# Sample values in four equal streams, NSA values woven among the keys, and RoPE by a lane shuffle

**Profiler page.** How to read it: one execution, slowest core, us unless ns; L and a number is a source line. 1 busy time by engine, 2 the same in 40 slices (tenths; PEclk the granted TensorE clock), 3 DMA queues, 4 the chain that set the end, 5 groups by cost and what they waited for, 6 DMA issues and landing times.

```text
span 2654.7 us, 43260 instructions
## 1 busy us (share of the span) xinstructions
PE 2432.7 (92%) x13319; PEld 1916.0 (72%) x13319; DVE 944.7 (36%) x1929; ACT 527.6 (20%) x1338; POOL 653.5 (25%) x588
## 2 busy tenths in 40 slices
PE   7998788778999999999999988877799999999997
PEld 5887444445888788888888764444468888888886
DVE  4106565321233532323231356652123254223423
ACT  1013222223222111110001232232322221111100
POOL 0000122121223434433300002212113243334331
PEclk9999898788999999999999998988899999999999
DMA  4444444172321323312335334434522213222220
GB/s 147 179 111 121 120 123 137 40 220 74 96 91 69 96 64 95 96 45 87 108 114 151 103 107 122 135 93 137 154 85 74 95 64 95 79 81 86 66 88 33
DMA packets 268843, 270.93 MB, mean 102 GB/s; under 512 B 29210, under 2 KB 228114, under 8 KB 268354
## 3 DMA queue, kind: packets, MB, share of 16 engines
q1 hardware_dynamic: 235186, 243.26, 29.4%
q10 hardware_dynamic: 33424, 24.79, 3.1%
HBM read 258.38 MB, written 17.97 MB: 104 GB/s over the span
## 4 chain that ended last, share of the span: by engine, by line
PE 82%; DVE 7%; issue 4%; ACT 2%; DMA 1%; SPq 1%; ACTq 1%; POOL 1%; DVEq 0%; POOLq 0%
PE ps L1125 35%; PE ps L1251 9%; PE ps L643 6%; PE ps L722 5%; PE ps L723 5%; PE ps L835 2%; PE ps L883 2%; PE ps L1020 2%; PE ps L791 2%; PE ps L944 2%; PE ps L678 1%; PE ps L677 1%; PE ps L729 1%; DVE arena L1828 1%; PE ps L904 1%
## 5 line engine op out<-in xcount | busy, mean ns | idle before, releaser
L1125 PE MATMUL ps<-hT,ring 128*128 128x260 f32 x1344 | 306.6, 386 | 5.6 <-DVE hT L1748 5.6
L1125 PEld LDWEIGHTS ps<-hT,ring 128*128 128x128 f32 x1344 | 257.3, 192 | 46.3 <-DVE hT L1748 6.5
L1638 POOL TENSOR_SCALAR ring<-ring,rr,gnat 128x31 f32<-128x31 f32 (+2 forms) x192 | 101.0, 535 | 501.6 <-DVE rr L1876 258.9
L1125 PE MATMUL ps<-hT,units 128*128 128x260 f32 x928 | 213.2, 382 | 0.0
L1125 PEld LDWEIGHTS ps<-hT,units 128*128 128x128 f32 x928 | 176.3, 190 | 27.1
L722 PE MATMUL ps<-hT,ring 128*128 128x260 f32 x640 | 192.6, 382 | 0.0
L723 PE MATMUL ps<-hT,ring 128*128 128x260 f32 x640 | 192.5, 382 | 0.0
L643 PE MATMUL ps<-cst,ring 128*128 128x128 f32 (+1 forms) x704 | 132.4, 305 | 60.1 <-POOL ring L1638 22.6
L643 PEld LDWEIGHTS ps<-cst,ring 128*128 128x128 f32 (+1 forms) x704 | 82.0, 148 | 111.9 <-issue 54.7
L1125 PE MATMUL ps<-arena,units 128*128 128x260 f32 x704 | 158.1, 383 | 0.4 <-DVE arena L2127 0.4
L1125 PEld LDWEIGHTS ps<-arena,units 128*128 128x128 f32 x704 | 133.6, 190 | 21.6 <-issue 1.2
(11 more groups left out here) (343 smaller groups left out, 4399.9 us busy)
## 6 DMA issues: line engine op xcount, KB each, us to landing
ring<-in_w_in SPq DMA_DIRECT2D x22, 2048.0 KB, 7.9
units<-in_cache_fox_kv SPq DMA_DIRECT2D x192, 128.0 KB, 2.3
ring<-in_w_ffn_gate SPq DMA_DIRECT2D x22, 1024.0 KB, 5.2
ring<-in_w_ffn_up SPq DMA_DIRECT2D x22, 1024.0 KB, 7.7
ring<-in_w_ffn_down SPq DMA_DIRECT2D x16, 1408.0 KB, 6.4
units<-in_cache_sb_kv SPq DMA_DIRECT2D x112, 128.0 KB, 2.2
units<-in_cache_nsa_cmp_kv SPq DMA_DIRECT2D x96, 128.0 KB, 2.7
units<-in_cache_nsa_sel_kv SPq DMA_DIRECT2D x192, 64.0 KB, 2.0
```

The source lines that it names most:

```text
L1125: last = mm(ps[:, bank, 0:H2], w[:, k, :], a[:, k, :], start=first and k == 0, stop=True, skip_group_check=True)
L1638: last = nc.gpsimd.tensor_scalar(p, p, one, gnat[:, i, c:c + 1], ALU.mult, ALU.mult)
```

**Old kernel.**

- median of 3 runs: 2655.43 us (2650.64 to 2660.32)
- profiled execution, its own time: 2656.45 us
- its span in the trace: 2654.7 us
- TensorE (PE) busy: 2432.7 us, 92%
- VectorE (DVE) busy: 944.7 us, 36%
- ScalarE (ACT) busy: 527.6 us, 20%
- GpSimd (POOL) busy: 653.5 us, 25%
- chain that ended last, share on PE: 82%
- mean granted TensorE clock: 0.954

**Computes.**

```python
def rope(x, pos):
    ...
    xr = x[..., :ROT_DIM].astype(jnp.float32)
    x1, x2 = xr[..., :half], xr[..., half:]
    rot = jnp.concatenate([x1 * cos - x2 * sin, x2 * cos + x1 * sin], axis=-1)
    return jnp.concatenate([rot.astype(x.dtype), x[..., ROT_DIM:]], axis=-1)
...
def nsa_attend(q, pos_q, gates, ck, cv, kvb, k_win, v_win, pos_win):
    ...
    o_c = jnp.einsum('bghtn,bngd->btghd', p_c, cv.astype(jnp.float32))      # compressed
    ...
    o_s = jnp.einsum('bghtk,bgtkd->btghd', p_s, v_s.astype(jnp.float32))    # selected blocks
    ...
    o_w = jnp.einsum('bghts,bsgd->btghd', p_w, v_win.astype(jnp.float32))   # sliding window
    ...
def stick_breaking(q, k, v, pos_q, pos_k):
    ...
    o = jnp.einsum('bhts,bshd->bthd', w, v.astype(jnp.float32))
    ...
def forgetting_attn(q, k, v, cum_q, cum_k, pos_q, pos_k):
    ...
    o = jnp.einsum('bhts,bshd->bthd', p, v.astype(jnp.float32))
    ...
```

**Change tried.** The rotation matrix and its products go; VectorE swaps the partner lanes with a stream shuffle instead, and the sign sits in the sine table. `value_s` now takes one sample's forgetting and stick-breaking values in four streams (each branch in two halves of the pages), two pages of each stream per call. The selected and window values move to `value_n`, four calls per layer, each for two samples, ahead of the value phase among the key steps, with units loaded in that order; they have an accumulator of their own. The cutoff between the key and the value phase goes from item 41 to item 37. The diff, without the renamings of constants and semaphore counts:

```diff
--- before.py
+++ after.py
@@ -47,8 +47,8 @@
 NATK = tuple(t for t in NAT if t not in NATV)
 
 CONST, _c = {}, 0
-for _n, _w in (("ident", P), ("rot", P), ("upper", P), ("ones", 7 * P), ("later", P), ("nupper", P),
-               ("nones", P), ("cos", T), ("sin", T), ("group", 64), ("row8", 8), ("row4", 8), ("mine", 8),
+for _n, _w in (("ident", P), ("upper", P), ("ones", 7 * P), ("later", P), ("nupper", P),
+               ("nones", P), ("cos", T), ("sin", T), ("group", 64), ("row8", 8), ("row4", 8), ("mine", 8), ("pick", 32),
                ("blk", NBLK - 2), ("fold", 28), ("cmp01", TT * 32),
                ("mcausal", P), ("mstrict", P), ("mcmp", TT * 32), ("onehot", 4 * P)):
     CONST[_n] = (_c, _w)
@@ -66,16 +66,16 @@
 
 UNITS = ([("cmp", b, h) for b in range(NS) for h in range(2)] + [("selk", b + 4 * i, 0) for b in range(4) for i in range(2)]
          + [("wink", b + 4 * i, 0) for b in range(4) for i in range(2)]
-         + [(k, b, h) for b in range(NS) for h in range(2) for k in ("fxk", "sbk")]
-         + [u for b in range(NS) for u in [("selv", b, 0)] + [(k, b, h) for h in range(2) for k in ("fxv", "sbv")] + [("winv", b, 0)]])
+         + [u for b in range(NS) for u in [(k, b, h) for h in range(2) for k in ("fxk", "sbk")]
+            + ([("selv", 2 * b - 6, 0), ("selv", 2 * b - 5, 0), ("winv", b - 3, 0)] if 3 <= b < 7 else [])]
+         + [(k, b, h) for b in range(NS) for h in range(2) for k in ("fxv", "sbv")])
 NU = len(UNITS)
 USLOTS, OWN_SLOTS = 8, 6
-NKU = UNITS.index(("selv", 0, 0))
 KSTEPS = {"cmp": 2, "selk": 2, "wink": 1, "fxk": 2, "sbk": 2}
 UT = (4, 5, 6, 7, 12, 13, 14, 15)
 NMG, NOUT = 6, 2
 NG = 2 * (NMG + NOUT) + NF
-ACT_CHAIN, DVE_CHAIN = 12, 88
+ACT_CHAIN, DVE_CHAIN = 12, 95
 PAIRS = [("nsa", t) for t in range(4)] + [("fox", 0), ("fox", 1)]
 
 SOFT = [(p, br) for p in range(4) for br in ("cmp", "sel", "win")] + [(4, "fox"), (5, "fox")]
@@ -145,6 +145,8 @@
             dec += [("turn_s", TURN_OF[("p_cmp",), 0]), ("turn_s", TURN_OF[("p_sel",), 0])]
         if i == WIN_END + 5:
             dec += [("turn_s", TURN_OF[("p_win",), 0])]
+        if i in range(WIN_END + 9, WIN_END + 16, 2):
+            dec.append(("value_n", (i - WIN_END - 9) // 2))
         early = 1 if i == WIN_END + 1 else len(turns) // 2
         dec += [("turn_s", TURN_OF[u, j]) for u, j, s in turns[:early]]
         if i:
@@ -170,7 +172,7 @@
         parts += [("stick", hd), ("sp", hd), ("behind", hd), ("stick_v", hd)]
 
 
-    cutoff = parts.index(("turn", 41, 0))
+    cutoff = parts.index(("turn", 37, 0))
     plan = []
     for a, b in ((parts[:cutoff], dec), (parts[cutoff:], val)):
         k = 0
@@ -208,12 +210,15 @@
 
 
 def u_dmas(u):
-    return {"cmp": 4, "selk": 8, "selv": 8, "wink": 1, "winv": 1}.get(u[0], 4)
+    return {"cmp": 4, "selk": 8, "selv": 8, "wink": 1, "winv": 2}.get(u[0], 4)
 
 
 def proj_bank(i):
 
     return 2 * ((i + (i > WINV)) % 2)
+
+
+PARTNER = [c + 8 if c < 8 else c - 8 if c < 16 else c for c in range(32)]
 
 
 def layer_counts():
...
@@ -686,15 +691,6 @@
                 last.then_inc(sems["cum_ps"], 1)
 
             def project(l):
-                def post(i):
-                    pe.wait_ge(sems["proj_ev"], at(pe, "proj_ev", l, i + 1))
-                    if i in ROPE:
-                        r = ROPE.index(i)
-                        if r >= 1:
-                            pe.wait_ge(sems["rope_done"], at(pe, "rope_done", l, r))
-                        mm(ps[:, 4, 0:H2], rot, PT[:, i, 0:H2], start=True, stop=True)
-                        mm(ps[:, 5, 0:H2], rot, PT[:, i, H2:T], start=True, stop=True).then_inc(sems["rot_ps"], 1)
-
                 def nat(i):
                     if i not in NAT:
                         return
...
@@ -745,11 +740,9 @@
                         for t in range(TT):
                             mm(ps[:, 5, 264 + 28 * t:292 + 28 * t], gateT[:, t * P:(t + 1) * P], C("fold"), start=True, stop=True)
                         mm(ps[0:NS, 4, 264:292], gateT[:, SEQ:T], C("fold"), start=True, stop=True).then_inc(sems["gate_ps"], 1)
-                    if i >= 1:
-                        post(i - 1)
                     if i >= 2:
                         nat(i - 2)
-                post(NT - 1)
+                pe.wait_ge(sems["proj_ev"], at(pe, "proj_ev", l, NT))
                 cumulate(l)
                 nat(NT - 2)
                 nat(NT - 1)
@@ -1048,6 +1041,7 @@
             def zs(l, part):
 
                 if part == 1:
+                    pe.wait_ge(sems["acc_n"], at(pe, "acc_n", l, 1))
                     pe.wait_ge(sems["s_ev"], at(pe, "s_ev", l, 4))
                     apart(pe)
                     for j in range(NPG):
@@ -1060,12 +1054,27 @@
                         last = mm(ps[:, 5, 0:(NPG - k) * 32], C("nones"), zsp[:, k * 32:256], start=False, stop=True, skip_group_check=True)
                     last.then_inc(sems["zc_ps"], 1)
 
-            def value_s(l, b, h):
+            def value_n(l, n):
+
+                if n == 0:
+                    pe.wait_ge(sems["kt_ev"], at(pe, "kt_ev", l, CMPT + TURN_OF[("p_win",), 0] + 1))
+                sel = [unit_in(pe, l, ("selv", 2 * n + i, 0)).rearrange("p (j c) -> p j c", j=8) for i in range(2)]
+                win = unit_in(pe, l, ("winv", n, 0)).rearrange("p (i j c) -> p i j c", i=2, j=4)
+                half_b = slice(32 * (n // 2), 32 * (n // 2) + 32)
+                for j in range(6):
+                    for s in range(4):
+                        to = ps[32 * s:32 * (s + 1), 7, n * P:(n + 1) * P]
+                        k = 4 * (s % 2) + j if j < 4 else 2 * (s % 2) + j - 4
+                        p, v = (PTs[:, k, half_b], sel[s // 2][:, k, :]) if j < 4 else (PTw[:, k, half_b], win[:, s // 2, k, :])
+                        last = mm(to, p, v, start=n == 0 and j == 0, stop=True, skip_group_check=True)
+                last.then_inc(sems["v_nsa"], 1)
+
+            def value_s(l, b, part):
 
 
 
                 sk = dict(stop=True, skip_group_check=True)
-                if (b, h) == (0, 0):
+                if (b, part) == (0, 0):
                     pe.wait_ge(sems["kt_ev"], at(pe, "kt_ev", l, CMPT + len(TURNS)))
                     pe.wait_ge(sems["z_w"], at(pe, "z_w", l, 1))
                     mm(ps[:, 6, 0:64], vnew[:, 0, :], DM[:, 0:64], start=True, **sk)
@@ -1075,23 +1084,18 @@
                     for f in range(2):
                         mm(ps[:, 6, 64 + f * 16:64 + (f + 1) * 16], vnew[:, 4 + f, :],
                            DM[:, 128:160].rearrange("a (b h) -> a b h", h=4)[:, :, 2 * f:2 * f + 2], start=False, **sk)
-                nsa = ("winv", b, 0) if h else ("selv", b, 0)
-                sn = unit_in(pe, l, nsa).rearrange("p (j c) -> p j c", j=8)
-                sf = unit_in(pe, l, ("fxv", b, h)).rearrange("p (j c) -> p j c", j=4)
-                sb_ = unit_in(pe, l, ("sbv", b, h)).rearrange("p (j c) -> p j c", j=4)
+                cached = [unit_in(pe, l, (k, b, h)).rearrange("p (j c) -> p j c", j=4) for k in ("fxv", "sbv") for h in range(2)]
                 bank = ps[:, 4 + 3 * (b % 2), :]
-                if h == 0 and b >= 2:
+                if part == 0 and b >= 2:
                     pe.wait_ge(sems["acc_up"], at(pe, "acc_up", l, b - 1))
-                half_b = slice(32 * (b // 4), 32 * (b // 4) + 32)
-                pn, rows, each = (PTw, slice(32, 64), 1) if h else (PTs, slice(0, 32), 2)
-                for j in range(4):
-                    fox = mm(bank[64:96, 0:256], PTf[:, 4 * h + j, :], sf[:, j, :], start=h == 0 and j == 0, **sk)
-                    stick = mm(bank[96:128, 0:256], zw[:, 4 * h + j, :], sb_[:, j, :], start=h == 0 and j == 0, **sk)
-                    for i in range(each * j, each * (j + 1)):
-                        sel = mm(bank[rows, 0:P], pn[:, i, half_b], sn[:, i, :], start=i == 0, **sk)
-                fox.then_inc(sems["v_fox"], 1)
-                stick.then_inc(sems["v_sb"], 1)
-                sel.then_inc(sems["v_sel"], 1)
+                for j in (2 * part, 2 * part + 1):
+                    for s in range(4):
+                        p = (PTf, zw)[s // 2][:, 4 * (s % 2) + j, :]
+                        last = mm(bank[32 * s:32 * (s + 1), 0:256], p, cached[s][:, j, :], start=j == 0, **sk)
+                        if j == 3 and s == 1:
+                            last.then_inc(sems["v_fox"], 1)
+                if part:
+                    last.then_inc(sems["v_sb"], 1)
 
             def attend(l):
                 pe.wait_ge(sems["cum_ev"], at(pe, "cum_ev", l, 1))
@@ -1101,17 +1105,16 @@
                 pe.wait_ge(sems["cum_parts"], at(pe, "cum_parts", l, 1))
                 for part in PLAN:
                     {"scores": scores, "turn": turn, "values": values, "stick": stick, "behind": behind, "stick_v": stick_v,
-                     "sc": sc, "turn_s": turn_s, "score_s": score_s, "news": news, "zs": zs, "value_s": value_s, "so": so, "up": up}.get(
```

(86 more changed lines are left out.)

**Outcome.** Run time went up by 2.3%.

| | before | after |
|---|---|---|
| median | 2653.03 us (4 runs) | 2719.77 us (2707.1 to 2722.8, 4 runs) |
| ratio, 95% interval | 1 | 1.0232 (1.0193 to 1.0272) |
| profiled execution: span | 2654.7 us | 2721.0 us |
| granted TensorE clock, mean | 0.954 | 0.932 |

The change made the kernel slower: 2.3% by the ratio, and 67 us between the two medians, where 21 us less had been forecast.

What follows compares the result with a forecast made beforehand. TensorE was taken to bound the kernel at both places touched, to different degrees. Rotation -12 us, values -8 us and tighter weaving of prompt items -1 us summed to -21 us, giving 2634 us, range 2617 to 2652.

Steps and rivals of the forecast that it cites:

- NSA comes back as eight calls of twelve passes of 128 columns: Selected and window values, moved out of the value calls: 10.5 us of TensorE at half a pass each, 21 us at a whole one.
- The strongest rival: Values used four slots at a time; each sample of both layers waits about 2 us: 32 us, about 2666 us; slower 0.06.
- The cutoff: Prompt items woven tighter with the keys: -1 us, as the items' chain only moves.
- The rotation: Projection: 56 TensorE passes of 260 columns go, -12 us; VectorE's added operation per tile, about 0.7 us, stays off the path.
- The four streams: Value calls fall from eight passes to four, 56 to 28 us; net of moved products -7 to -17 us, counted as -8.

**Why the prediction was wrong.**

It forecast 2634 us (2617 to 2652) and faster; the kernel took 2719.8 us. Point by point:

- **The main cause: SyncE's issue queue, which the sum did not have.** The selected values of a sample are eight separate pages, so moving them among the keys put 64 more issues per layer, beside the windows, into the one queue that loads the keys. From one issue to the next it took 0.6 to 0.7 us for 64 KB, 128 KB or 512 KB alike. The queue's round for a sample grew from 15.1 to 26.7 us, TensorE waited for cache units that it had not waited for before, and the key phase (from the sample's first scores to its last forget-log product) went from 198 to 226 us in layer 1 and from 196 to 227 us in layer 2, although four prompt items had left it. In the kernel before with the cutoff at item 37, so without these four items, and nothing else changed, it took 183.5 and 180.1 us; the growth from there, 43 and 47 us, is about that of four rounds of the queue. With the selected values of a sample loaded by one transfer instead of eight (the same bytes in the same slots, but pages in another order, so other values) the kernel took 2657.3 us, 62 us less. The other way round, the kernel before with the key loads of four samples merely split in two, 64 issues more per layer and not a byte more, took 2743.1 us, 88 us more. So neither the bandwidth nor the slots but the issues made most of the loss.
- **A late unit cost twice.** In the kernel before with the split key loads TensorE ran the same 1113 instructions in the key phase of layer 1 as without the split, but was busy 176.2 us instead of 165.2, at a granted clock of 0.82 instead of 0.88; the other 31 of the 42 us by which the phase grew were idle time. In the changed kernel three of four calls for the moved values, each behind 4.5 to 5.7 us of idle time, ran at a granted clock of 0.50 and took 2.79 us instead of 1.52.
- **The step that failed** is "NSA comes back as eight calls of twelve passes of 128 columns" with its price of 10.5 to 21 us: the moved values were priced on the engine that multiplies alone, and not on the queue that loads them. I looked for late loads only in the value phase (from the key phase to the prompt's first stick-breaking score), where the waits of before showed some 6 us of them. The strongest rival was loads arriving late in the value phase for want of slots, 32 us; after the change no product of that phase waited for a transfer in either layer. The loads arrived late where they had been moved to, as they were issued late.
- **The cutoff, a second step that failed**, was taken as -1 us, as the prompt items' chain would only move. By itself, in the kernel before, it cost 23 us (2675.3 against 2652.4); back at 41 it gave 29 us in the changed kernel (2690.6) and 16 us in the one with a single transfer per sample (2641.0 against 2657.3). By itself it made the value phase 22 and 15 us longer and the key phase only 14.5 and 15.6 us shorter. The rest of what it cost lies behind these two phases, and its cause stays open.
- **The rotation** was right. From the start of the projection to the first sample scores the kernels with the products took 235.7 to 240.0 us in a layer (three kernels, two layers), those with the shuffle 229.4 to 234.3 us: the means, 231.6 for the changed kernel and its three variants and 237.8 for the kernel before and its two, differ by 6.2 us a layer, 12 in all, as forecast. The shuffle took 0.730 us on VectorE, where 0.7 had been estimated, and hid.
- **The four streams** were right in direction, with the moved products set against them, as the forecast of -8 us did. At the same cutoff of 41, and with the single transfer, the value phase was 4.9 us shorter in both layers (111.3 and 113.0 against 116.2 and 117.9), and the key phase, which took the moved products, 0.2 and 4.3 us longer (198.2 and 200.0 against 198.0 and 195.7): 5 us in all.

So the parts that the forecast counted, 12 and 8 us, were worth 14 us together, with the cutoff set aside: without the extra issues and with the old cutoff the kernel took 2641.0 us against 2655.0. Against the kernel before, as timed beside each, the cutoff alone gave 23 us more; with the rest of the change, but a single transfer per sample, 2 us more, so the rest took back 21; and with eight transfers per sample 67 us more, so the issues added 64 to 65.

The Trainium skill, "DMA: Bandwidth & Descriptors", section "Issuing engines are not separate DMA queues", says that issuing from several engines only saves the sequencer's time to initiate a transfer, which is usually small beside the transfer. In this trace it was not small: one issue took about 0.6 us against 1.9 us from issue to landing of a 64 KB page, and transfers overlap while the issues of a queue do not. From 374 to 403 us of the changed kernel the queue issued without waiting for a slot while the DMA engines were half busy (0.49). The Trainium skill, in the section "Rules for kernel authors" of the same page, advises to coalesce many small transfers; here eight pages by one issue gave back 62 us.

What was not tried: issuing the selected values from another engine's queue, which would keep the pages of the page table.

**What to carry to other kernels.**

When loads move to another phase, count the issues as well as the bytes: list the issuing engine's queue from the timeline, take its round before and after, and see how much of its waiting for free slots lies in that very phase. Count the lower clock too: what follows idle time may run at the lower level, as the split key loads showed (11 of 42 us). Waits of a queue for slots are not spare time that can all be spent: with the key loads of four samples split in two, only 10 of 29 us could be. And a change that moves a cutoff between two woven lists together with a load should be timed in parts, since a small gain and two losses may stand in one number.

**What the hardware showed.**

- Issuing took about the same time for very different sizes: from one issue to the next 0.6 us for pages of 64 KB and of 128 KB and 0.7 us for transfers of 512 KB. The issuing instruction shows 0.33 us of it for a page of either size.
- Splitting a load into two partition halves more than doubled its issue time (eight halves of 64 KB in 5.8 us where four pages of 128 KB took 2.6) and gained nothing: 64 such splits a layer made the kernel 3.3% slower (1.0312 to 1.0346).
- The same 1113 instructions of TensorE were busy 165.2 us where their operands were in time and 176.2 us where key loads came late, at granted clocks of 0.88 and 0.82.
- Products of 32 output rows with 128 columns each kept pace four abreast: a call of `value_n`, 24 products in 48 passes, took 1.52 us at a granted clock of 1.00, twelve rounds of 0.113 us and the run-out, which is half of the 0.219 us of a pass of 256 columns. At a granted clock of 0.50 it took 2.79 us, with rounds of 0.215 us.
